# Expert weights read in four equal chunks of 896 columns instead of one of 512 and three of 1024

## The diff under test

The four chunks have 896 columns each. A gate or up unit is 2 rows of 896 columns, 1792 in all, and each row of it is one packet of 3584 bytes. A piece of 512 and one of 384 columns go into two banks. Down of a chunk has seven rows of j, in units of 2, 2, 1 and 2 (`DOWN_PARTS`). An expert has 48 units, 32 of gate and up and 16 of down. Each chunk has two subs, of four and of three parts, taken with a step of 7; the first expert chunk so gets a second sub, turned after all of gate of chunk 1, and `NSUB` is 8. The first gate unit waits for both halves of the gathered rows.

```diff
-MOE_CHUNKS = [(0, W)] + [(f, 2 * W) for f in range(W, EFF, 2 * W)]
+MC = EFF // 4
+MJ = MC // P
+MOE_CHUNKS = [(f, MC) for f in range(0, EFF, MC)]
+DOWN_PARTS = [(0, 2), (2, 2), (4, 1), (5, 2)]
...
-        order.extend(("down", c, q) for q in range(2 * MOE_CHUNKS[c][1] // W))
+        order.extend(("down", c, q) for q in range(len(DOWN_PARTS)))
...
-    moe_down = od_w_down.rearrange("o e (c p j) n -> (o e) c p j n", p=P, j=W // P)
+    moe_down = od_w_down.rearrange("o e (c p j) n -> (o e) c p j n", p=P, j=MJ)
...
+    def pieces_of(w):
+
+        return [(m, slice(W * m, min(W * m + W, w))) for m in range(-(-w // W))]
...
-        NSUB = EFF // W
-        SUBS = [list(range(f // W, (f + w) // W)) for f, w in MOE_CHUNKS]
         NCH = len(MOE_CHUNKS)
+        NSUB = 2 * NCH
+        SUBS = [[2 * c, 2 * c + 1] for c in range(NCH)]
+        SUB_J = [(0, 4), (4, MJ - 4)]
...
-                        src = down_w[SUBS[c][q // 2], :, 2 * (q % 2):2 * (q % 2) + 2, :]
+                        first, count = DOWN_PARTS[q]
+                        src = down_w[c, :, first:first + count, :]
...
                         used(UP_AT[1])
+                        turned_silu(e, 1)
                         keep_gate(e, 1)
+                        used(UP_AT[1] + 1)
+                        turned_high(e, 1)
...
-                    for m in range(w // W):
-                        cols = slice(W * m, W * m + W)
+                    for m, cols in pieces_of(w):
+                        out = ps[:, bank + m, 0:cols.stop - cols.start]
...
-                f = W * (s - SUBS[c][0])
+                first, count = SUB_J[s % 2]
                 for part in range(2):
-                    for j in range(4):
-                        first = SEQ * part + HALF * j
-                        ins = pe.matmul(ps[:, 7, first:first + HALF], work[:, part, f + j:f + W:4], fold64[:],
+                    for j in range(count):
+                        out = SEQ * part + HALF * j
+                        ins = pe.matmul(ps[:, 7, out:out + HALF], work[:, part, first + j:MC:MJ], fold64[:],
                                         start=True, stop=True)
...
-                    pe.wait_ge(xg_ready, 2 * e + 1)
-                    gate(e, 0, 0)
                     pe.wait_ge(xg_ready, 2 * e + 2)
-                    gate(e, 0, 1)
-                    up(e, 0, 0, 1)
+                    gate(e, 0, 0, 1, 2, 3)
+                    up(e, 0, 0, 1, 2, 3)
                     gate(e, 1, 0, 1)
                     if e in SMALL:
...
                         turn(e, 0, 0)
                         gate(e, 1, 2, 3)
+                        turn(e, 1, 0)
                         up(e, 1, 0, 1, 2, 3)
                         pe.wait_ge(y_copied, e)
-                        down(e, 0, 0, 1)
+                        down(e, 0, 0, 1, 2, 3)
```

More of the change, by code:

```diff
@@ L119, in moe_plan @@
             starts.append(len(order))
-            order.extend((kind, c, q) for q in range(KD * w // UNIT))
+            order.extend((kind, c, q) for q in range(KD // (UNIT // w)))
         if c:
@@ L211, in shape_of @@
             return units[n][1:]
-        kind, c, _ = moe_order[(n - U_MOE) % PER]
-        w = D if kind == "down" else MOE_CHUNKS[c][1]
+        kind, c, q = moe_order[(n - U_MOE) % PER]
+        if kind == "down":
+            return DOWN_PARTS[q][1], D
+        w = MOE_CHUNKS[c][1]
         return UNIT // w, w
+    def pieces_of(w):
+        return [(m, slice(W * m, min(W * m + W, w))) for m in range(-(-w // W))]
     def slot_of(n):
@@ L1088, in silu @@
                     act.wait_ge(g_hT_done, NSUB * e)
-                act.activation(work[:, 0, 0:w], ps[:, 4:4 + w // W, :].rearrange("p a n -> p (a n)"), ACT.Silu)\
+                act.activation(work[:, 0, 0:w], ps[:, 4:6, :].rearrange("p a n -> p (a n)")[:, 0:w], ACT.Silu)\
                     .then_inc(g_silu_done, 1)
@@ L1097, in keep_gate @@
                 act.wait_ge(g_hT_done, NSUB * e + SUBS[c][0])
-                act.activation(work[:, 0, 0:w], ps[:, 4:4 + w // W, :].rearrange("p a n -> p (a n)"), ACT.Copy)\
+                act.activation(work[:, 0, 0:w], ps[:, 4:6, :].rearrange("p a n -> p (a n)")[:, 0:w], ACT.Copy)\
                     .then_inc(g_silu_done, 1)
@@ L2540, in down @@
                     for jj, m in ((0, 0), (1, 0), (0, 1), (1, 1)) if final else ((0, 0), (0, 1), (1, 0), (1, 1)):
-                        j = 2 * (q % 2) + jj
+                        if jj >= count:
+                            continue
+                        j = first + jj - SUB_J[s % 2][0]
+                        opens, closes = c == 0 and first + jj == 0, c == NCH - 1 and first + jj == MJ - 1
                         cols = slice(W * m, W * m + W)
@@ L2557, in g_transpose_h @@
                     pe.wait_ge(g_hT_ready, NSUB * e + s)
-                f = W * (s - SUBS[c][0])
-                for j in range(4):
-                    ins = pe.transpose(ps[:, 7, P * j:P * j + P], work[:, 1, f + j:f + W:4], ident[:])
+                first, count = SUB_J[s % 2]
+                for j in range(count):
+                    ins = pe.transpose(ps[:, 7, P * j:P * j + P], work[:, 1, first + j:MC:MJ], ident[:])
                 ins.then_inc(g_hT_done, 1)
@@ L2616, in _ @@
                         gate(e, 2, 0, 1)
-                        turn(e, 1, 1)
+                        turn(e, 2, 1)
                         gate(e, 2, 2, 3)
-                        turn(e, 2, 1)
+                        turn(e, 3, 1)
                         if e + 1 < NE:
@@ L2686, in dense_columns @@
                                         k = nk * q + kk
-                                        for m in range(w // W):
-                                            cols = slice(W * m, W * m + W)
-                                            ins = three(ps[:, 4 + 2 * t + m, :], xT_hi[:, k, ts], xT_lo[:, k, ts],
+                                        for m, cols in pieces_of(w):
+                                            out = ps[:, 4 + 2 * t + m, 0:cols.stop - cols.start]
+                                            ins = three(out, xT_hi[:, k, ts], xT_lo[:, k, ts],
                                                         wh[:, kk, cols], wl[:, kk, cols], k == 0, k == KD - 1)
```

183 lines of the change are left out of this document (99 added, 84 removed).

## The program it belongs to

```python
def swiglu(h, wg, wu, wd):
    return (jax.nn.silu(h @ wg) * (h @ wu)) @ wd

def moe_swiglu(h, w_router, w_gate, w_up, w_down):
    ...
    for e in range(N_EXPERTS):           # 8 experts
        y = y + gates[..., e:e + 1] * swiglu(h, w_gate[e], w_up[e], w_down[e])
    return y
```

## The kernel as it stood

| what | value |
|---|---|
| median of three runs | 1429.4 us |
| profiled execution, whole | 1420.63 us |
| its span, first to last instruction | 1418.8 us |
| instructions | 16608 |
| granted TensorE clock, mean | 0.986 of full speed |
| HBM read | 432.20 MB |
| layer 0 and attention of layer 1, up to about | 461 us |
| the eight experts | 461 to 1406 us |

### Profiler output for the unedited kernel

The page is one execution under the profiler, slowest core; times in us unless marked ns, Lnnn a source line. Parts: engine busy times, 40 slices in busy tenths (PEclk is TensorE's granted clock), DMA queues, the critical chain, the costliest instruction groups (busy, mean ns, idle before and its releaser), DMA issues.

```text
span 1418.8 us, 16608 instructions
## 1 busy us (share of the span) xinstructions
PE 1369.0 (96%) x6550; PEld 1143.2 (81%) x6550; DVE 1097.6 (77%) x871; ACT 940.6 (66%) x767; POOL 49.3 (3%) x51
## 2 busy tenths in 40 slices
PE   8999999999999999999999999999999999999887
PEld 7886788887988788877888878878887878888766
DVE  4786644556465988888898898798898889888796
ACT  3565534335455677777777788687777777777764
POOL 0000000000010000000000000000000000002000
PEclk9999999999999999999999999999999999999998
DMA  9744455555632899999999999999999989999993
GB/s 311 214 159 149 155 205 178 178 179 177 224 119 92 334 373 382 379 387 399 322 407 390 364 400 407 393 366 398 379 374 414 408 324 397 394 368 392 412 360 115
DMA packets 136643, 439.13 MB, mean 310 GB/s; under 512 B 11520, under 2 KB 28912, under 8 KB 120816
## 3 DMA queue, kind: packets, MB, share of 16 engines
q1 hardware_dynamic: 130688, 424.24, 80.0%
q0 software_dynamic: 3392, 12.07, 2.5%
q10 hardware_dynamic: 2480, 1.69, 0.4%
HBM read 432.20 MB, written 5.78 MB: 309 GB/s over the span
## 4 chain that ended last, share of the span: by engine, by line
PE 73%; DVE 17%; ACT 5%; DMA 3%; issue 3%; ACTq 0%; SPq 0%; DVEq 0%
PE ps L2003 18%; PE ps L2005 18%; PE ps L2004 18%; DVE lo L1286 12%; PE ps L2575 7%; PE ps L2495 4%; PE ps L2496 4%; ACT hi L790 2%; DMA raw<-in_od_w_gate_dram 2%; PE ps L2560 1%; DMA wr<-in_od_w_router_dram 1%; ACT work L1098 1%; DVE work L1312 0%; PE ps L2299 0%; DMA x<-in_x_dram 0%
## 5 line engine op out<-in xcount | busy, mean ns | idle before, releaser
L1286 DVE TENSOR_TENSOR lo<-raw,hi 128x2048 fp32r<-128x2048 f32 (+1 forms) x403 | 904.9, 2285 | 102.9 <-ACT hi L790 101.2
L790 ACT ACTIVATE hi<-raw 128x2048 fp32r<-128x2048 f32 (+1 forms) x403 | 766.8, 1914 | 206.4 <-PE ps L2005 157.0
L2003 PE MATMUL ps<-hi,xT_hi 128*128 128x512 f32 (+1 forms) x752 | 294.6, 392 | 7.2 <-DVE lo L1286 4.6
L2005 PE MATMUL ps<-hi,xT_lo 128*128 128x512 f32 (+1 forms) x752 | 290.0, 386 | 0.0
L2004 PE MATMUL ps<-lo,xT_hi 128*128 128x512 f32 (+1 forms) x752 | 289.7, 385 | 0.0
L2495 PE MATMUL ps<-hi,xT_hi 128*128 128x512 f32 x448 | 187.4, 418 | 12.0 <-DVE lo L1286 11.0
L2496 PE MATMUL ps<-lo,xT_hi 128*128 128x512 f32 x448 | 181.4, 405 | 0.0
L2003 PEld LDWEIGHTS ps<-hi,xT_hi 128*128 128x128 f32 x752 | 141.7, 188 | 38.3 <-issue 5.5
L2005 PEld LDWEIGHTS ps<-hi,xT_lo 128*128 128x128 f32 x752 | 141.4, 188 | 28.7
L2004 PEld LDWEIGHTS ps<-lo,xT_hi 128*128 128x128 f32 x752 | 141.6, 188 | 26.4
L2495 PEld LDWEIGHTS ps<-hi,xT_hi 128*128 128x128 f32 x448 | 88.5, 198 | 45.5 <-DVE lo L1286 19.9
(11 more groups left out here) (327 smaller groups left out, 1223.9 us busy)
## 6 DMA issues: line engine op xcount, KB each, us to landing
raw<-in_od_w_gate_dram SPq DMA_DIRECT2D x112, 1024.0 KB, 8.4
raw<-in_od_w_up_dram SPq DMA_DIRECT2D x112, 1024.0 KB, 9.4
raw<-in_od_w_down_dram SPq DMA_DIRECT2D x112, 1024.0 KB, 8.3
raw<-in_od_w_qkv_dram SPq DMA_DIRECT2D x12, 1024.0 KB, 5.2
raw<-in_ev_w_gate_dram SPq DMA_DIRECT2D x11, 1024.0 KB, 5.2
raw<-in_ev_w_up_dram SPq DMA_DIRECT2D x11, 1024.0 KB, 5.1
raw<-in_ev_w_down_dram SPq DMA_DIRECT2D x11, 1024.0 KB, 5.1
raw<-in_ev_w_in_dram SPq DMA_DIRECT2D x4, 1024.0 KB, 11.1
```

Of the source, the lines that this page charges most:

```text
L790: act.activation(unit(hi, n), unit(raw, n), ACT.Copy).then_inc(hi_ready, 1)
L1286: dve.tensor_tensor(unit(lo, n), unit(raw, n), unit(hi, n).bitcast(F32), ALU.subtract)\
L2003: pe.matmul(out, s_hi, m_hi, start=start, stop=False, skip_group_check=True)
L2005: return pe.matmul(out, s_lo, m_hi, start=False, stop=stop, skip_group_check=True)
```

## On the chip

The edit cost 0.99% of the run time.

The changed kernel takes 1441.2 us (median of 7, 1439.0 to 1447.7) beside 1426.3 us (median of 7, 1425.5 to 1433.1) of the kernel before on the same chip: ratio 1.0099, 95% interval 1.0076 to 1.0122. The forecast was 1436, ratio 1.0046. On another chip the same two kernels gave 1.0083 (1.0054 to 1.0112). So the loss is real and 11 to 15 us, about twice the +6.6 us of the sum.

What follows compares the result with a forecast made beforehand. PE alone was taken to bound LARGE experts, DVE and the turns together SMALL ones. LARGE +3.4, SMALL +5.2 and the relief -2 sum to +6.6 us on the 1429.4 us median: 1436 us, range 1420 to 1451.

Steps and rivals of the forecast that it cites:

- the sign that the prediction set for itself: Wrong if LARGE (even, after first) experts differ from 120.3 us by over 1, or SMALL (odd) on average move over 3.
- LARGE, the pieces: Gate and up of LARGE experts: 48 more matmuls at 0.0133 us over their columns, +0.64 us an expert.
- LARGE, the pitch: Gate and up of LARGE experts: a 512-column matmul every 0.2267 us, one of 384 columns every 0.1733 us.
- LARGE, the transpose group: Transposes of h in LARGE experts form eight groups, not seven; a group costs 0.21 us by itself.
- SMALL, turns and gaps: SMALL experts: turns stay 24.6 us; short gaps +1.4 us, long gaps -5.8, and -0.4 for smaller last units.
- SMALL, the start: First turn of a SMALL expert comes after 10 units, not 6: 17.9 us into the expert, +6.1 us.
- The relief: DVE's waits for hi: the even packet rate gives back 2 us, with 0 and 8 us as bounds.
- Packets of 3584 bytes at 400 GB/s: Gate and up transfers: a packet takes 143 ns; an expert's transfers take 109.2 us, close to the bound but not it.
- rival (b): Slower: gate and up packets of 3584 bytes move no faster than 2048 did, 1459 us; chance 0.12 with the stride.
- The strided weight load: Transposes and turns read h at step 7, not 4, for nothing more; at the other end +31 us.
- Rival (c): Slower: eight turns lower the clock more often than seven, DVE's cover in LARGE is short; +5 to +12 us, chance 0.13.
- Rival (a): Faster: shorter second turns in SMALL experts keep the clock up, 14.5 us back, 1424; with DMA waits 1416; chance 0.30.

Runs made afterwards that it cites:

- experiment 4: Kernel before, LARGE experts only: second 512 columns of each gate and up row as two pieces of 256; 1439.4 us in one execution, LARGE experts 121.7.
- Experiments 3: Changed kernel, LARGE experts only: second piece of each gate or up row 512 columns, not 384; 1482.9 us in one execution, LARGE experts 130.3.
- experiment 7: Kernel before, its first chunk turned in two subs of two parts, so eight turns an expert; ratio 0.9992.
- experiment 6: Kernel before, all gate and up units read from contiguous rows of the down weights in 8192-byte packets; 1428.8 us, ratio 1.0008.
- experiment 2: Changed kernel, the rows of gate and up units at a pitch of 4096 bytes in their slots, not packed; 1442.2 us, ratio 1.0083.
- experiment 5: Changed kernel, gate and up units read from contiguous rows of the down weights in 7168-byte packets; 1438.0 us, ratio 1.0073.

## Looking back

### Why the prediction came out too low

The direction of the sum, its range (1420 to 1451) and its regimes stood; the size did not, and "slower", with 0.42 only just ahead of "same", was not a firm call. That 1441.2 us also lies inside the forecast's own 1430 to 1442 is luck. By the sign that the prediction set for itself it is wrong: LARGE experts take 121.4 us, 1.1 from its 120.3, where 1 was allowed; SMALL ones moved by 2.95 on average, just under its 3. Point by point:

- **LARGE, the pieces** (+0.64 each): right; by the same rule 144 more matmuls were to cost 1.9 us in experiment 4, and they cost 2.2.
- **LARGE, the pitch**: the step that failed. "One of 384 columns should take 0.1733 us", and 512 still 0.2267. Each was read in a long row of one width. Mixed they take 0.206 us on average and not 0.200, of which 0.002 was there before too (its gate and up matmuls average 0.2287 over the expert, not 0.2267): +1.3 us an expert, +5 for four. The trace of before has the first sign of it: right behind the earlier trace rows, after the transposes, starts are 0.23 to 0.24 apart and settle only some twelve matmuls later.

```profile
718.04 0.39 PE L2004 MATMUL ps<-lo,xT_hi 128*128 128x512 f32 x1
718.27 0.40 PE L2005 MATMUL ps<-hi,xT_lo 128*128 128x512 f32 x1
718.51 0.40 PE L2003 MATMUL ps<-hi,xT_hi 128*128 128x512 f32 x1
718.74 0.39 PE L2004 MATMUL ps<-lo,xT_hi 128*128 128x512 f32 x1
```

- **LARGE, the transpose group** (+0.21): wrong. It took four transposes at 0.067 us; they take 0.12 (718.04 - 0.227 - 717.34 over four), so what seemed the group's cost was their own, and their number stays 28. Experiments 3 and 7 show the eighth group free.
- **SMALL, turns and gaps**: right to 0.7 us in each segment, and in the sum, where their errors cancel. That the added turn is free, experiment 7 shows.
- **SMALL, the start** (17.9 us, +6.1): mis-sized, +6.5 with DMA nearly out of the way and +7.3 on average with it.
- **The relief** ("-2" from the even packet rate): the second step that failed. It needed DVE to wait because of packets before; in experiment 6 its wait stays 12.9 us of 13.3 and the time does not move. And ten units in a row need 473 GB/s, where the earlier trace rows had 410. It should have been a cost, of 2 to 3 us.
- **Packets of 3584 bytes at 400 GB/s**: right, 412 in a stretch of gate and up alone; rival (b) falls.
- **The strided weight load** (0): right. The loads of the turns have a median of 325 ns at step 7, beside the 329 of the earlier trace rows:

```profile
L2606 PEld LDWEIGHTS ps<-fold,work x448: 303/325/329, 605.5 to 1418.9; 128*128 128x128 f32 x150
```

  The transposes' loads have 198 ns at step 7 beside 209 at step 4. The Trainium skill (SBUF — State Buffer, in Door 1: The DMA port swizzle) has fp32 strided for free up to 4, with a penalty for each access on a new line. The trace does not bear out that a step of 4 is free, 209 ns for 140 at step 1 in the earlier trace rows, nor does a step of 7 cost more than one of 4.
- **The clock**: left out of the sum, it costs about +6 us. Rival (c) has the sign and the size (+5 to +12), but not the mechanism: there are not more stretches of low clock. Rival (a) has half of a mechanism: no turn of 12 passes has one. But the stretches behind those turns stood in long gaps before, where they cost nothing. Most of its 14.5 us were not the clock's either: three stretches in short gaps at 1.5 us are 4.4, and the rest is the work that occurs once, in experts 1 and 7.

### What to carry to other kernels

A pitch read in a long row of equal matmuls holds for such a row only; where a change mixes widths in the inner loop, bound the pitch by rows with mixed widths too, and by one of the width in between. Before booking a relief for a resource, look for the place at which it is late; and compare the rate at which a longer run-up consumes it with the rate at which it is delivered. A stretch of low clock, or an added turn, cost time here only where PE set the pace: ask of each gap who paces it before pricing what falls into it, and count the stretches by place and not only in sum, as one profile has few.

### What was unexpected of the hardware

PE takes 0.2267 us a matmul only in a long row of 512 columns. In one that alternates with 384 or 256 the 512-column ones take 0.23 to 0.24, and matmuls of 448 columns by themselves 0.205 on average in place of 0.200. Neither the layout of the moving rows in SBUF (experiment 2) nor the size of their packets (experiment 5) changes it. The cause stays open.

The kernel with fewer stretches of low clock lost more time by them. They stand at the end of turns of 16 passes and never at one of 12, and what each costs, 1.5 us or nothing, is decided by the engine that paces the gap behind it.
